# A two-layer encoder trunk on eight cores: one MLP chunk instead of two woven between the pooling tiles

## The chip, the cores and the metric

The kernel runs on the 8 cores of one Trainium2 chip. Every core runs the same program on its own rows and never talks to another. Each core has five engines with a queue each: TensorE (PE) for matmuls, VectorE (DVE), ScalarE (ACT), GpSimd (POOL), and SyncE (SP), which here only issues DMAs. An engine takes its instructions strictly in the order of the program and waits on semaphores that other engines raise. The metric is the device time in microseconds of the slowest core.

## The reference

Two layers with a residual stream x of width 1024. Layer 0 mixes by pooling, layer 1 by a gated depthwise convolution, and each is followed by an MLP with a squared ReLU:

```python
h = rmsnorm(x, norm_mix[0])                       # layer 0: four channel groups g, windows 2, 4, 8, 16
d_g = trailing_mean(h_g, window_g) - h_g
x = x + concat_g(d_g @ w_pool[g]) * pool_scale
a = relu(rmsnorm(x, norm_mlp[0]) @ w_up[0])       # D_FF = 4096
x = x + (a * a) @ w_down[0]
b, c, v = split(rmsnorm(x, norm_mix[1]) @ w_conv_in)   # layer 1
x = x + (b * causal_conv3(c * v)) @ w_conv_out
x = x + sqrelu_mlp(rmsnorm(x, norm_mlp[1]), w_up[1], w_down[1])
y = rmsnorm(x, norm_final)
```

The prompt has 16384 rows (2048 a core), the sample 32 streams of 64 rows (256 a core). The last 15 normalised rows of the pooling mixer and the last 2 gated rows of the convolution are outputs too.

## The kernel before

**Tiles.** A core holds x in its memory (`X`) as 18 tiles of 128 rows, tiles 0 to 15 for the prompt and 16 and 17 for the sample, and tile 18 (`HALO`), 2 rows ahead of its prompt part that the convolution needs. `hT` is the normalised x, transposed, in bf16.

**Chunks.** An MLP is cut into 8 chunks of 512 of its 4096 hidden columns, the convolution into 4. A chunk's weights fill one of two buffers `W[0]`, `W[1]` in 8 pieces, which DMA brings and POOL scales and casts (L933, L936). Chunk c uses buffer c % 2, and the pieces of chunk c + 2 follow when chunk c is done. `ITS` lists pairs (chunk, group of tiles), in the order in which they are worked on. A group is four tiles (0 to 3), the sample with the halo (4), or a half: two tiles (5 to 12, `HALVES`). For one pair, four `up` steps (L598: 8 matmuls with 256 columns for a half, 512 for a full group) give the hidden columns, ACT takes their ReLU to `r` (L709), DVE multiplies `r` by the PSUM value into `aT` (L825). Then two `down` steps for each tile (L610: 4 matmuls with 512 columns) give the output, which DVE adds to `X` (L832). The ups of one pair are woven with the downs of the pair before (`merged`).

**Pooling.** A loop over ticks in `plan` (L213) runs the pooling mixer, one tile a tick, in the order `POOL_ORDER` = 0 to 7, 18, 8 to 17. For a tile t the steps are, over four ticks:

- `pool_h`: ACT computes row statistics of x (L662, L665, L669), DVE scales x to bf16 (L769; L766 for tiles 16, 17)
- `pool_band`: PE multiplies by a band matrix (L552, L554; 16 matmuls, 128 and 16 columns), DVE and ACT each copy half to `dTs` (L801, L696)
- `pool_mix`: PE multiplies by `w_pool` (L573, 8 matmuls of 256 columns), DVE adds to `X` (L811, two halves)
- `norm`: ACT computes statistics of the new x (L662 again), POOL scales it to `hb` (L899)
- `turn`: PE transposes `hb` (L586, 8 of 128 columns), DVE copies it to `hT` (L815). The tile is now ready for the MLP.

In tick k (tile number k of the order) the program holds, in this order, `pool_h` of k + 2, `norm` of k - 1, `pool_band` of k + 1, some MLP steps, `pool_mix` of k, some MLP steps, `turn` of k - 1, some MLP steps. The variable `mlp` of L214 is the number of MLP steps in a tick, and `advance` hands out a third of it at each place, rounded. An `up` of tiles that are not all turned yet stops the handing out until they are (`ready`). What is left of `ITS` after the last tick follows as a plain row. Ticks 4 to 8 also hold the loads of X tiles 8 to 17, issued from ACT's queue, and ticks 4 to 7 the pieces of chunk 1.

All results of PE go round through eight PSUM banks, one for each step (two for `pool_band` and `pool_mix`), so that PE is at most eight banks ahead of DVE and ACT. All steps stand in one list, and each engine goes through that list and does its own part of each step. Nothing is rearranged afterwards.

Of the kernel before, what the change touches and what calls it, by code (L numbers as in the profile page):

```python
# [52 lines left out]
def _iterations():  # L53
    s = SAMPLE
    p = HALVES
    its = [(0, p[0]), (0, p[1]), (0, p[2]), (1, 0), (0, p[3]), (0, p[4]), (1, 1), (0, p[5]), (0, p[6]), (1, 2),
           (0, p[7]), (0, s), (1, 3), (1, s)]
    for ci in range(2, len(CHUNKS)):
        its += [(ci, g) for g in [s] + (HALVES if ci == len(CHUNKS) - 1 else [0, 1, 2, 3])]
    return its  # L60


ITS = _iterations()


# [23 lines left out]
def plan():  # L89
# [22 lines left out]
    def turn(e):  # L112
        seq.append(("turn",) + e)
        turned.add(e[:2])
# [77 lines left out]
    def advance(n):  # L192
        while n > 0 and ahead and (ahead[0][0] not in ("up", "cin") or ready(ahead[0])):
            emit(ahead.pop())
            ahead.extend([s for s in [next(work, None)] if s])
            n -= 1
# [4 lines left out]
    def normed(k):  # L201
        if 0 <= k < n:
            started.append(norm(POOL_ORDER[k], 1))

    def pieces(ci, *ks):
        seq.extend(("piece", ci, k) for k in ks)

    def xloads(*ts):
        seq.extend(("xload", t) for t in ts)
# [1 line left out]
    xloads(HALO, 0, 1)  # L211
    seq.append(("pool_h", HALO))
    for tick in range(-2, n + 2):  # L213
        mlp = 0 if tick < 3 else 4 if tick < 7 else 7  # L214
        if tick + 2 < n and POOL_ORDER[tick + 2] != HALO:
            seq.append(("pool_h", POOL_ORDER[tick + 2]))
        if -2 <= tick < 3:
            xloads(*[[2, 3], [4], [5], [6], [7]][tick + 2])
        normed(tick - 1)
        if 0 <= tick + 1 < n:  # L220
            seq.append(("pool_band", POOL_ORDER[tick + 1]))
        if tick == -1:
            seq.append(("pool_weights",))
        advance((mlp + 1) // 3)
        if 0 <= tick < n:
            seq.append(("pool_mix", POOL_ORDER[tick]))
        if tick == 0:
            seq.append(("pool_weights_s",))
        advance((mlp + 2) // 3)
        if 0 <= tick - 1 < n:  # L230
            turn(started.pop(0))
        advance(mlp // 3)
        if 0 <= tick + 1 < n and POOL_ORDER[tick + 1] in (15, 16, 17):
            seq.append(("npool", POOL_ORDER[tick + 1]))
        if 1 <= tick < 4:
            pieces(0, *[[0, 1], [2, 3, 4], [5, 6, 7]][tick - 1])
        if tick == 3:
            seq.append(("pool_state",))
        if 4 <= tick < 9:
            xloads(2 * tick, 2 * tick + 1)  # L240
        if 4 <= tick < 8:
            pieces(1, 2 * tick - 8, 2 * tick - 7)
# [74 lines left out]
def build_program():  # L317
# [88 lines left out]
    def bank(k):  # L406
        return ps[k % 8]

    seq = plan()
    C = Counts(seq)  # L410
    due = C.due
# [729 lines left out]
```

## Time and profile before

| | |
|---|---|
| time, 3 runs | 1551.33 us median (1390.16 to 1651.61) |
| the profiled execution's own time | 1392.05 us |
| its span (slowest core, core 6) | 1390.5 us |
| the other cores' spans | 1384.4 to 1387.6 us |
| PE busy | 1337.8 us (96%) |
| DVE busy | 873.9 us (63%) |
| ACT busy | 392.2 us (28%) |
| POOL busy | 299.9 us (22%) |
| chain that ended last | PE 92%; ACT 2%; DVE 2%; issue 1%; DMA 1%; POOL 1% |

The page is of one execution; times are counted from the span's start. The first matmul steps of the MLP run at 34.65 us. The pooling ticks last until about 185 us, and from there the rest of the program is chunks alone. "PEclk" is the clock that TensorE was granted, as a share of 2.4 GHz. A start column is the one to read for a step's price: a matmul's duration holds its pipeline's end, so that the next step starts before the one ahead of it has ended by its duration.

### The profile page before, as it was taken

What the parts mean: (1) busy time and instruction counts of PE and PEld (TensorE: products, weight loads), DVE (VectorE), ACT (ScalarE), POOL (GpSimd) and SP (SyncE); (2) the same over time, 40 slices, a digit from 0 to 9 for tenths busy, and PEclk for the clock granted to TensorE, in tenths of its full rate; (3) what the DMA queues carried; (4) which work ended last, traced back from release to release, by engine and by line L of the source; (5) the groups of instructions that cost most, each with busy time, mean ns of one, the idle gap of its engine ahead of it and who ended that gap; (6) DMA issues with size and microseconds to landing.
All of it is one profiled execution on the core that took longest, in us unless ns stands there. A gap on an engine that the chain in (4) does not pass through costs nothing.

```text
span 1390.5 us, 24611 instructions; the slowest of 8 cores (1384.4 to 1390.5 us)
## 1 busy us (share of the span) xinstructions
PE 1337.8 (96%) x7344; PEld 682.0 (49%) x7344; DVE 873.9 (63%) x1424; ACT 392.2 (28%) x881; POOL 299.9 (22%) x369
## 2 busy tenths in 40 slices
PE   3799999999999999999999999999999999999997
PEld 2555554444444444454545454544444444444464
DVE  5576765555555555667777776755555555555576
ACT  5454421111111111453222234511111111111155
POOL 2421123021110202343304022511112020201033
PEclk9899999999999999999999999999999999999999
DMA  9630035031312312212303021203122130302024
GB/s 296 208 103 2 7 107 170 1 122 31 91 60 63 89 33 77 63 46 77 96 27 122 1 68 55 93 32 120 50 73 87 36 122 1 122 18 74 1 107 167
DMA packets 30140, 108.40 MB, mean 78 GB/s; under 512 B 3849, under 2 KB 4105, under 8 KB 29890
## 3 DMA queue, kind: packets, MB, share of 16 engines
q1 hardware_dynamic: 27378, 97.27, 22.0%
q10 hardware_dynamic: 2640, 9.57, 2.2%
q8 instruction: 69, 1.13, 0.3%
q14 instruction: 53, 0.43, 0.1%
HBM read 97.04 MB, written 9.79 MB: 77 GB/s over the span
## 4 chain that ended last, share of the span: by engine, by line
PE 92%; ACT 2%; DVE 2%; issue 1%; DMA 1%; POOL 1%; ACTq 0%; DVEq 0%; POOLq 0%
PE ps L610 36%; PE ps L598 36%; PE ps L624 12%; PE ps L635 4%; PE ps L586 2%; ACT junk L662 1%; DMA X<-xin 1%; PE ps L573 1%; POOL hb L899 0%; DVE X L832 0%; POOL W L933 0%; ACT sd L665 0%; DVE hT L815 0%; PE ps L552 0%; DVE yb L854 0%
## 5 line engine op out<-in xcount | busy, mean ns | idle before, releaser
L610 PE MATMUL ps<-W,aT 128*128 128x512 bf16 x2368 | 571.1, 380 | 0.9 <-DVE aT L825 0.5
L598 PE MATMUL ps<-hT,W 128*128 128x512 bf16 (+2 forms) x2816 | 559.3, 341 | 8.3 <-DVE hT L815 7.7
L832 DVE TENSOR_TENSOR X<-ps,X 128x512 f32<-128x512 f32 (+1 forms) x736 | 480.2, 683 | 11.3 <-PE ps L610 10.9
L825 DVE TENSOR_TENSOR aT<-ps,r 128x512 bf16<-128x512 f32 (+2 forms) x352 | 209.1, 594 | 400.8 <-ACT r L709 395.8
L709 ACT ACTIVATE r<-ps 128x512 f32<-128x512 f32 (+2 forms) x352 | 182.2, 520 | 776.5 <-PE ps L598 743.2
L598 PEld LDWEIGHTS ps<-hT,W 128*128 128x128 bf16 x2816 | 272.9, 98 | 257.2 <-issue 13.4
L610 PEld LDWEIGHTS ps<-W,aT 128*128 128x128 bf16 x2368 | 227.6, 97 | 254.8 <-issue 6.6
L624 PE MATMUL ps<-hT,W 128*128 128x512 bf16 (+2 forms) x960 | 196.4, 360 | 2.4 <-DVE gT L862 2.4
L933 POOL TENSOR_SCALAR W<-stage,gcolsb 128x512 bf16<-128x512 f32 x120 | 82.6, 704 | 507.8 <-PE ps L598 415.6
L624 PEld LDWEIGHTS ps<-hT,W 128*128 128x128 bf16 x960 | 93.1, 98 | 100.3 <-issue 8.3
L899 POOL TENSOR_SCALAR hb<-X,rs 128x1024 bf16<-128x1024 f32 (+1 forms) x56 | 65.5, 1170 | 253.2 <-ACT rs L669 226.5
L662 ACT ACTIVATE junk<-X 128x1024 bf16<-128x1024 f32 (+2 forms) x93 | 97.4, 1047 | 15.1 <-DMA X<-xin 7.9
L936 POOL TENSOR_SCALAR W<-stage 128x1024 bf16<-128x1024 f32 x60 | 62.7, 1046 | 96.9 <-DMA stage<-wst 62.3
L942 POOL TENSOR_SCALAR W<-stage,gcolsb 128x256 bf16<-128x256 f32 x96 | 49.0, 530 | 119.2 <-PE ps L624 57.5
L635 PE MATMUL ps<-W,gT 128*128 128x512 bf16 x288 | 70.7, 379 | 0.0
L854 DVE SCALAR_TENSOR_TENSOR yb<-u,cwb,yb 128x512 f32<-128x512 f32 (+1 forms) x40 | 29.7, 743 | 38.1 <-ACT yb L735 38.1
L735 ACT ACTIVATE yb<-u,cwb 128x512 f32<-128x512 f32 (+1 forms) x40 | 27.2, 679 | 85.2 <-DVE u L849 85.2
L586 PE MATMUL ps<-identb,hb 128*128 128x128 bf16 (+1 forms) x448 | 34.4, 220 | 14.7 <-POOL hb L899 12.4
L586 PEld LDWEIGHTS ps<-identb,hb 128*128 128x128 bf16 (+1 forms) x448 | 28.9, 99 | 29.5 <-issue 20.6
L635 PEld LDWEIGHTS ps<-W,gT 128*128 128x128 bf16 x288 | 27.2, 97 | 29.4 <-issue 2.3
L815 DVE COPY hT<-ps 128x1024 bf16<-128x1024 bf16 (+1 forms) x56 | 37.2, 663 | 4.0 <-PE ps L586 3.9
L849 DVE TENSOR_TENSOR u<-ps,v_sb 128x512 f32<-128x512 f32 (+1 forms) x40 | 25.3, 633 | 14.8 <-PE ps L624 10.0
(58 smaller groups left out, 392.4 us busy)
## 6 DMA issues: line engine op xcount, KB each, us to landing
stage<-wst SPq DMA_DIRECT2D x152, 512.0 KB, 4.3
X<-xin ACTq DMA_DIRECT2D x18, 512.0 KB, 7.1
y<-yo SPq DMA_DIRECT2D x18, 512.0 KB, 2.7
X<-wst SPq DMA_DIRECT2D x8, 512.0 KB, 22.3
wpf<-w_pool SPq DMA_DIRECT2D x1, 1024.0 KB, 10.5
psbb<-psb SPq DMA_DIRECT2D x1, 512.0 KB, 12.9
gb0b<-gb SPq DMA_DIRECT2D x1, 512.0 KB, 25.0
gfinb<-gfin SPq DMA_DIRECT2D x1, 512.0 KB, 5.5
```

Source lines behind the costliest of these rows:

```text
L586: mm = e.transpose(out=to[:, d, 0:R], in_=hb[b][0:R, d * 128:(d + 1) * 128], identity=ident[0:R, 0:R])
L598: mm = e.matmul(bank(kp)[:, 0:n], w_up_of(ci % 2)[:, d, fb * 128:(fb + 1) * 128], hT[:, d, c0:c0 + n], start=d == 0, stop=d == 7)
L610: mm = e.matmul(bank(kp)[0:R, :], aT[it % 2][:, fb, off:off + R], w_down_of(ci % 2)[:, fb, dh * 512:(dh + 1) * 512], start=fb == 0, stop=f ...
L624: mm = e.matmul(bank(kp + x)[:, 0:n], w_cin_of(ci % 2)[:, sec, d, jj * 128:(jj + 1) * 128], hT[:, d, c0:c0 + n], start=d == 0, stop=d == 7)
L635: mm = e.matmul(bank(kp), gT[it % 2][:, jj, off:off + 128], w_cout_of(ci % 2)[:, jj, dh * 512:(dh + 1) * 512], start=jj == 0, stop=jj == 1)
L662: e.activation(out=junk[0:rows, :], in_=X[0:rows, t, :], func=AF.Square, accum_out=ss[0:rows, col:col + 1]).then_inc(act_st, 1)
L709: e.activation(out=r_sb[kr % 2][:, 0:n], in_=bank(kp)[:, 0:n], func=AF.Relu).then_inc(act_relu, 1)
L825: e.tensor_tensor(out=aT[it % 2][:, fb, 0:n], in0=bank(kp)[:, 0:n], in1=r_sb[kr % 2][:, 0:n], op=ALU.mult).then_inc(dve_ps, 1)
L832: e.tensor_tensor(out=x, in0=bank(kp)[0:R, :], in1=x, op=ALU.add).then_inc(dve_ps, 1)
L899: e.tensor_scalar(out=hb[b][0:R, :], in0=X[0:R, t, :], scalar1=rs[0:R, col:col + 1], scalar2=1.0, op0=ALU.mult, op1=ALU.mult).then_inc(poo ...
L933: op = e.tensor_scalar(out=w_up_of(ci % 2)[:, 2 * piece + a, :], in0=st[:, a * 512:(a + 1) * 512], scalar1=gcols[:, c:c + 1], scalar2=1.0, ...
L936: op = e.tensor_scalar(out=w_down_of(ci % 2)[:, piece - 4, :], in0=st, scalar1=1.0, scalar2=1.0, op0=ALU.mult, op1=ALU.mult)
```

## The change

The list of pairs and the number of steps a tick are changed, nothing else:

```diff
@@ -53,8 +53,7 @@
 def _iterations():
     s = SAMPLE
     p = HALVES
-    its = [(0, p[0]), (0, p[1]), (0, p[2]), (1, 0), (0, p[3]), (0, p[4]), (1, 1), (0, p[5]), (0, p[6]), (1, 2),
-           (0, p[7]), (0, s), (1, 3), (1, s)]
+    its = [(0, g) for g in p] + [(0, s), (1, 0), (1, 1), (1, 2), (1, 3), (1, s)]
     for ci in range(2, len(CHUNKS)):
         its += [(ci, g) for g in [s] + (HALVES if ci == len(CHUNKS) - 1 else [0, 1, 2, 3])]
     return its
@@ -211,7 +210,7 @@
     xloads(HALO, 0, 1)
     seq.append(("pool_h", HALO))
     for tick in range(-2, n + 2):
-        mlp = 0 if tick < 3 else 4 if tick < 7 else 7
+        mlp = 0 if tick < 3 else 5
         if tick + 2 < n and POOL_ORDER[tick + 2] != HALO:
             seq.append(("pool_h", POOL_ORDER[tick + 2]))
```

The pairs are the same ones, 108 in all, with the same matmuls. Three full groups of chunk 1, with 12 ups of 512 columns and 24 downs, leave the pooling ticks. They and the rest of chunk 1 stand behind the sample of chunk 0. From the first pair of chunk 2 on, both programs are alike. The line numbers behind the list are one lower in the new program.

First place: DVE's rows from just before the mix adds of tile 9 (L811, L810) to the first `aT` of the pair with tiles 8 and 9, the pair behind the halo tile. Its `turn` copies (L815, L814) are those of tiles 8 and 9. Before:

```order
L832 TENSOR_TENSOR X<-ps,X 128x512
L811 TENSOR_TENSOR X<-ps,X 128x512 x2
L832 TENSOR_TENSOR X<-ps,X 128x512
L825 TENSOR_TENSOR aT_49<-ps,r_52 128x256
L832 TENSOR_TENSOR X<-ps,X 128x512
L815 COPY hT<-ps 128x8x128
L832 TENSOR_TENSOR X<-ps,X 128x512
L769 TENSOR_SCALAR h_0_67<-X,rs 128x1024
L801 CAST dTs_74<-ps 128x512
L811 TENSOR_TENSOR X<-ps,X 128x512 x2
L815 COPY hT<-ps 128x8x128
L825 TENSOR_TENSOR aT_50<-ps,r_51 128x256
```

And of the change, at the same place:

```order
L831 TENSOR_TENSOR X<-ps,X 128x512
L810 TENSOR_TENSOR X<-ps,X 128x512 x2
L814 COPY hT<-ps 128x8x128
L768 TENSOR_SCALAR h_0_67<-X,rs 128x1024
L800 CAST dTs_74<-ps 128x512
L810 TENSOR_TENSOR X<-ps,X 128x512 x2
L814 COPY hT<-ps 128x8x128
L824 TENSOR_TENSOR aT_50<-ps,r_51 128x256
```

Between the mix adds of tile 9 (the first L811) and the copy of tile 8 stood two downs and an up, and a third down behind the copy; now nothing of the MLP stands between the mix of tile 9 and the first up of tiles 8 and 9.

Second place: two ticks further on, DVE's rows from the bf16 scaling of tile 14 (`h_2_69`) to that of tile 15 (`h_3_70`). Before:

```order
L769 TENSOR_SCALAR h_2_69<-X,rs 128x1024
L801 CAST dTs_74<-ps 128x512
L832 TENSOR_TENSOR X<-ps,X 128x512
L825 TENSOR_TENSOR aT_49<-ps,r_52 128x512
L811 TENSOR_TENSOR X<-ps,X 128x512 x2
L832 TENSOR_TENSOR X<-ps,X 128x512
L825 TENSOR_TENSOR aT_49<-ps,r_51 128x512
L832 TENSOR_TENSOR X<-ps,X 128x512
L815 COPY hT<-ps 128x8x128
L825 TENSOR_TENSOR aT_49<-ps,r_52 128x512
L832 TENSOR_TENSOR X<-ps,X 128x512
L769 TENSOR_SCALAR h_3_70<-X,rs 128x1024
```

Of the change:

```order
L768 TENSOR_SCALAR h_2_69<-X,rs 128x1024
L800 CAST dTs_74<-ps 128x512
L824 TENSOR_TENSOR aT_49<-ps,r_52 128x256
L831 TENSOR_TENSOR X<-ps,X 128x512
L810 TENSOR_TENSOR X<-ps,X 128x512 x2
L814 COPY hT<-ps 128x8x128
L824 TENSOR_TENSOR aT_50<-ps,r_51 128x256
L768 TENSOR_SCALAR h_3_70<-X,rs 128x1024
```

The tick held three ups of 512 columns and four downs; it now holds two ups of 256 columns and one down, and its last up (`aT_50`) is the first of a new pair and follows right behind the copy of the second of its two tiles.

## Rows read from the trace of the kernel before

**Rows 1.** The page's slices (40, each 34.8 us), tenths of busy time and clock
```profile
PE   3799999999999999999999999999999999999997
PEclk9899999999999999999999999999999999999999
```
**Rows 2.** Stretches: us, busy (x instructions) of each engine, PE clock, DMA share, GB/s
```profile
66.19:184.94 118.75, 110.34 (x841) 69.23 (x841) 86.41 (x145) 56.35 (x139) 19.41 (x16) 0.97 0.18 51
184.94:214.62 29.68, 29.68 (x168) 16.08 (x169) 16.93 (x29) 5.49 (x12) 9.58 (x12) 1.00 0.40 125
107.33:110.89 3.56, 3.56 (x17) 2.03 (x18) 0.43 (x2) 1.42 (x3) 0.00 (x0) 0.52 0.02 5
147.64:151.93 4.29, 4.29 (x29) 3.03 (x30) 1.79 (x3) 2.90 (x7) 0.00 (x0) 0.60 0.00 0
```
**Rows 3.** PE's waits, 66.19 to 214.62 us: total us, times, longest us
```profile
PE ps L598 <- DVE hT L815: 5.4, 3, 2.9
PE ps L586 <- DVE X L811: 1.8, 1, 1.8
PE ps L586 <- POOL hb L899: 1.2, 2, 0.9
```
**Rows 4.** Order of time, PE: start us, duration us, what, [idle before <- releaser]
```profile
72.73 0.61 PE L586 MATMUL ps<-identb,hb 128*128 128x128 bf16 x8 [0.87 <-POOL hb L899]
...
99.08 1.04 PE L598 MATMUL ps<-hT,W 128*128 128x256 bf16 x8
...
102.12 0.22 PE L552 MATMUL ps<-bandsb,h 128*128 128x128 bf16 x1
...
102.78 1.03 PE L573 MATMUL ps<-wp_p,dTs 128*128 128x256 bf16 x8
105.57 0.61 PE L586 MATMUL ps<-identb,hb 128*128 128x128 bf16 x8 [1.76 <-DVE X L811]
107.33 1.74 PE L598 MATMUL ps<-hT,W 128*128 128x256 bf16 x8 [1.15 <-DVE hT L815]
...
114.86 1.02 PE L610 MATMUL ps<-W,aT 128*128 128x512 bf16 x4
115.72 1.04 PE L598 MATMUL ps<-hT,W 128*128 128x256 bf16 x8
116.59 0.61 PE L586 MATMUL ps<-identb,hb 128*128 128x128 bf16 x8
117.04 1.03 PE L610 MATMUL ps<-W,aT 128*128 128x512 bf16 x4
...
147.64 1.11 PE L598 MATMUL ps<-hT,W 128*128 128x256 bf16 x8 [2.90 <-DVE hT L815]
```
**Rows 5.** The same view, ACT and POOL: from a ReLU to the next `hb`
```profile
66.36 0.38 ACT L709 ACTIVATE r<-ps 128x256 f32<-128x256 f32 x1 [3.61 <-PE ps L598]
...
100.21 0.38 ACT L709 ACTIVATE r<-ps 128x256 f32<-128x256 f32 x1 [2.89 <-PE ps L598]
100.49 1.05 ACT L662 ACTIVATE junk<-X 128x1024 bf16<-128x1024 f32 x1
...
102.22 1.04 ACT L662 ACTIVATE junk<-X 128x1024 bf16<-128x1024 f32 x1
...
104.20 1.12 POOL L899 TENSOR_SCALAR hb<-X,rs 128x1024 bf16<-128x1024 f32 x1 [5.91 <-ACT rs L669]
```
**Rows 6.** The same view, ACT and DVE: a copy to `hT`, then statistics to mix adds
```profile
106.29 0.69 DVE L815 COPY hT<-ps 128x1024 bf16<-128x1024 bf16 x1 [0.74 <-PE ps L586]
...
111.46 1.04 ACT L662 ACTIVATE junk<-X 128x1024 bf16<-128x1024 f32 x1
...
114.18 0.42 DVE L825 TENSOR_TENSOR aT<-ps,r 128x256 bf16<-128x256 f32 x1 [1.10 <-ACT r L709]
...
115.12 1.28 DVE L811 TENSOR_TENSOR X<-ps,X 128x512 f32<-128x512 f32 x2
...
116.31 0.41 DVE L825 TENSOR_TENSOR aT<-ps,r 128x256 bf16<-128x256 f32 x1
```

## The prediction, made before the changed kernel ran

> **What bounds the kernel now.** I read the page's slices first [rows 1]: PE is busy nine tenths and more in all slices but the first two and the last, at full clock. The view of stretches then parts the time [rows 2]. I cut it at 66.19 us, because up to there both programs give PE the same steps but for two or three swapped neighbours; at 184.94 us, where the sample's first up of chunk 0 starts and the pooling is over; and at 214.62 us, the first step of chunk 2, from where both programs are the same. Between 184.94 and 214.62 PE has no idle time at all. Between 66.19 and 184.94 it is busy for 110.34 of 118.75 us, so it waits 8.41 us. So PE bounds the whole, and inside the pooling a second thing bounds it in places: the waits view [rows 3] names the copy of a turned tile (DVE hT, 5.4 us in 3 waits) and POOL's `hb`. The reader is to see that these are waits for the pooling's chain, and that the other engines have room left in this stretch: DVE is busy 86.41 of the 118.75 us, 73%, against 16.93 of 29.68 behind it.
>
> The order of time gives what stands behind a wait [rows 4]. At 102.78 the mix of tile 10 runs; then PE waits 1.76 us, turns tile 9 at 105.57, waits 1.15 us more for the copy, and starts the first up of tiles 8 and 9 at 107.33, 1.76 us behind the turn. That up takes 1.74 us, double, and in the stretch from 107.33 to 110.89 the granted clock is 0.52, the 1.2 GHz level. Again at 147.64, behind an idle time of 2.90 us: 0.60 over 4.29 us [rows 2, 4]. The loss is 3.56 x 0.48 = 1.7 us and 4.29 x 0.40 = 1.7 us. So the pooling stretch costs 8.41 + 3.4 = 11.8 us more than its matmuls at full clock.
>
> **What the change does.** The sum of PE's work is the same. 12 ups of 512 columns and 24 downs move from the pooling ticks to behind them. They are what filled PE while the chain of a tile (statistics, `hb`, turn, copy) ran. The time changes by the difference of PE's waits and clock losses between 66.19 us and the first step of chunk 2, and by nothing else: 11.8 us before, and what follows, after.
>
> **Prices,** from start to start [rows 4]: up of 256 columns 0.87 us (115.72 to 116.59), mix the same (as many columns), down 0.86, turn 0.45, band 0.66 (102.12 to 102.78). ACT's side [rows 4, 5]: from an up's start to its ReLU 1.13 (99.08 to 100.21); from there to the start of the `norm` statistics 2.01 (the `pool_h` statistics of 1.73 stand between, to 102.22); from there to `hb` 1.98 and to the turn 3.35 (105.57). A ReLU is thus followed by a turn 5.36 us later, and 6.37 where the tick issues two X loads on ACT (66.36 to 72.73). DVE's side [rows 6]: from the `norm` statistics to the first `aT` product of the tick 2.72 (111.46 to 114.18), because the ReLU stands behind the statistics in ACT's queue; product and one down's add 0.94; the mix adds 1.19; from the copy's start to the dependent up 1.04 (106.29 to 107.33).
>
> **A pair of ticks after the change.** Chunk 0 alone supplies 8 steps for two tiles. `mlp = 5` cannot be met: in every second tick the handing out stops at the first up of the next pair, whose second tile is turned at that tick's end. Let the first up of a pair start at V. Tick one: up, band, down, up, mix, down, up: the last of these starts at V + 4.99 = T. The second tick's `norm` statistics start at T + 1.13 + 2.01 = T + 3.14. Its turn can start at T + 6.49; PE has only turn, down, band, up, down, mix in between and is through at T + 5.44. The next pair's first up needs the copy. By the turn that would be T + 6.49 + 1.76 = T + 8.25. By DVE's queue, where the copy stands behind the tick's product, down add and mix adds, it is T + 3.14 + 2.72 + 0.94 + 1.19 + 1.04 = T + 9.03. The later holds. So a pair lasts 4.99 + 9.03 = 14.02 us, with work of 2 x (0.66 + 0.87 + 0.45) + 4 x 0.87 + 4 x 0.86 = 10.88: **3.14 us of wait a pair**, where before the full groups' steps filled it.
>
> **The stops in order,** waits in us:
> - Turn of tile 6: its ReLU is the same, so it stays at 72.73, with one step less ahead of it: 0.87 + 0.87 = 1.74.
> - First up of tiles 6, 7: the last ReLU ahead runs at about 71.6, with X loads; statistics at 74.6, the up 5.89 later at 80.5; PE is through at 77.3: 3.2 less the turn, 2.75.
> - Halo turn: V + 1.13 + 6.37 = 88.0 with V = 80.5, PE through at 86.4: 1.6.
> - First up of tiles 8, 9: the tick has no MLP step at all. The mix of tile 9 ends at 92.4, its adds at about 93.7, turn of tile 9 at 97.05, up at 98.8; PE through at 94.4: 3.95. Before, the same stop cost 2.91.
> - Tiles 10, 11 and tiles 12, 13: 3.14 each.
> - Tiles 14, 15: DVE also has two `npool` products and dearer scalings there; they fit mostly into its waits, I take 3.5.
> - Turn of tile 17 and the sample's first up: 0.9 + 1.3 = 2.2.
>
> Together 22.0 us. Then the clock. Before, PE did nothing but a turn in the 3.68 us ahead of 107.33 and fell to 1.2 GHz; behind the third wait for the copy, 5.4 - 2.9 - 1.15 = 1.3 us ahead of 184.94, the clock stayed at 1.00 [rows 2, 3]. The new stops leave PE with nothing but a turn for 3.0 to 3.6 us, some 4.6 us at tiles 8, 9, so they resemble the first kind more. Each fall delays the last up of the next tick by 1.75 us (3.6 us at half speed) and nothing hides that, since statistics wait for that up. With n falls the change is 22.0 - 11.8 + 1.75 n = 10.2 + 1.75 n. There are six stops; the one at tiles 8, 9 is near certain, I choose n = 3: **+15.5 us**, 1392.05 + 15.5 = 1407.5.
>
> **Other parts.** The weights of chunk 2 wait for the end of chunk 0 and now have some 41 us more until they are used; there was no wait for them before either, since PE never waited from 184.94 to 214.62 [rows 2], so this brings nothing. The pieces of chunk 1 and the X loads stand in the same ticks as before and go by the same counts; chunk 1 is needed some 80 us later: nothing. The moved steps cost behind the pooling what they cost in any chunk, 12 x 1.73 + 24 x 0.86 = 41 us, with 1.73 for twice the columns, and PE waits for nothing there. The swapped steps before 66.19 us stand between the same waits for `hb` and change nothing; if that cover were gone, it is a step's 0.87 us.
>
> **Bounds.** Below: only tiles 8, 9 fall (n = 1: 11.95), the copy is never late behind DVE's queue (3 x 0.78 less), and the halo's and tile 17's turns are in time (2.5 less): +7. Above: all six fall (20.7), and DVE is later by a mix add pair of 1.2 us at each of five stops, as it was at 147.64, where the up waited 2.90 us behind DVE's queue: +27.
>
> **The rivals.**
> - *The clock falls at every stop.* The Trainium skill, TensorE: Matmul & The Clock Gate, section "HAM oscillation": where a burst of matmuls is shorter than the wait behind it, the clock falls in each wait and each burst starts cold. As a mechanism of this kernel: n = 6, +20.7, 1413. For it: both long stops of before fell. Against: bursts of 10.9 us lie between the waits.
> - *The stops are hidden.* The ticks are shorter, and so is the queue of DVE: its backlog made the 2.90 us wait at 147.64 and some of the 1.3 ahead of 184.94. If the chain follows PE closely, waits stay at about 8 to 12 us: 1388 to 1397. Against: the `norm` statistics start behind the last ReLU whatever the tick holds, 6.49 us of chain against 5.44 of work.
> - *Slower by over 2%.* The clock does not come back between the stops. From 80 us to the end of the pooling PE has some 57 us of work; at 1.2 GHz it takes 114, and no wait is left beside it. The sample's first up would be at 80.5 + 114 = 194.5 instead of about 157: +15.5 + 37 = 1445. It decides once some 10 to 11 stretches of 3.6 us run at 1.2 GHz rather than six. Against: before it was back at full after 3.56 and 4.29 us.
> - *Faster by over 2%.* There is only 11.8 us to win in the stretch, 0.8%, so this needs something outside it; nothing speaks for it.
>
> **Chances.** The forecast (3 falls, give or take one, 1403 to 1412) 0.5; every stop falls, or DVE later still, 1412 to 1420, 0.2; hidden, 0.18; slower by over 2%, 0.11; faster 0.01. The range, from a part of the hidden case to the upper bound, is 1396 to 1420. A measurement of this kernel tells about 2% from no change, 28 us here: faster 0.01, same 0.88, slower 0.11. The time is meant for an execution such as the profiled one, which is at the lowest of the three runs (1390.16); their median of 1551.33 is far above it, and the sum does not explain that.
>
> **What would show it.** PE's waits for `DVE hT` grow from 5.4 us to about 12, in six waits of 1.2 to 3 us, and those at turns from 1.8 + 1.2 to about 10; the sample's first up at about 157 us; slices 3 to 5 of PE at 7 or 8 instead of 9; first ups behind the stops at 1.74 us. The pairs last 14 us, 15.8 behind a fall. Wrong would be: pairs of 11 to 12 us (the chain is shorter than I make it), ups at 0.87 behind all stops (no falls), the clock at 0.5 through whole pairs, or a new wait behind the pooling, at the pieces of chunk 2.

## The result, and the profile after

The changed kernel took 1408.8 us (median of four executions; 1407.3 to 1409.8 in those used for the comparison), the kernel before 1389.8 and 1390.2 us. The ratio is **1.0128, with the interval [1.0108, 1.0148]**: slower by 1.3%, and far clearer than the interval's 0.2%. The profiled execution took 1407.33 us with a span of 1405.7 us, against 1392.05 and 1390.5 before: +15.3 us. The profiled execution of before is some 2 us above the others of that kernel, so by the medians the change costs 18 us. In some executions the cores of one die, or in some kernels below two neighbouring cores, ran longer at a lower mean clock (one of the changed kernel's four executions took 1540.2 us so; two cores at 0.97 cost about 20 us, in four of the ten executions of kernel 2 and in none of 40 of the kernel before), and the times below are of the other executions unless said.

The page of the changed kernel, its slices and the chain by engine:

```profile
PE   3778899999999999999999999999999999999997
PEclk9889999999999999999999999999999999999999
...
PE 90%; ACT 3%; DVE 3%; issue 2%; DMA 1%; POOL 1%; ACTq 0%; DVEq 0%; POOLq 0%
```

Beside [rows 1] slices 3 to 5 of PE fell from 9 to 7, 8 and 8; all later ones are as before. The view of stretches of the changed kernel (core 5, columns as in [rows 2]): first the three that part the time, cut where the first up of tiles 4 and 5, the sample's first up and the first step of chunk 2 start, then what follows each stop of PE:

```profile
63.28:158.77 95.49, 76.69 (x657) 53.37 (x657) 63.77 (x109) 49.63 (x127) 20.29 (x17) 0.89 0.22 67
158.77:229.89 71.12, 71.12 (x360) 34.76 (x361) 39.54 (x65) 12.65 (x24) 10.88 (x14) 1.00 0.20 60
229.89:1405.70 1175.81, 1160.84 (x6017) 569.03 (x6015) 731.85 (x1184) 297.78 (x652) 243.68 (x308) 0.99 0.22 69
...
63.28:68.50 5.22, 5.22 (x34) 3.38 (x35) 0.67 (x2) 2.45 (x6) 2.06 (x2) 0.67 0.87 271
79.42:85.50 6.08, 6.08 (x36) 4.05 (x37) 1.60 (x3) 3.29 (x8) 0.00 (x0) 0.50 0.50 132
100.69:106.00 5.31, 5.31 (x33) 3.45 (x34) 1.49 (x3) 3.07 (x8) 0.00 (x0) 0.51 0.00 0
117.17:122.00 4.83, 4.83 (x48) 3.71 (x49) 1.85 (x4) 3.33 (x9) 0.00 (x0) 1.00 0.00 0
131.64:136.00 4.36, 4.36 (x44) 3.61 (x45) 2.50 (x3) 2.96 (x7) 0.00 (x0) 1.00 0.04 9
146.12:150.50 4.38, 4.38 (x21) 2.68 (x22) 2.21 (x3) 1.92 (x5) 0.84 (x1) 0.61 0.03 7
```

Chunk 2 starts at 229.89 instead of 214.62 us, +15.27, and from there to the end both kernels take the same: 1175.81 us, and 1390.5 - 214.62 = 1175.88 before. So the whole loss lies ahead of chunk 2. In the pooling stretch PE idles 95.49 - 76.69 = 18.80 us, against 8.41 in the stretch of before [rows 2]. The clock falls behind four stops: 0.33 x 5.22 + 0.50 x 6.08 + 0.49 x 5.31 + 0.39 x 4.38 = 9.1 us, against 3.4 before. The four stretches are cut where the clock is back at full.

PE's waits of the changed kernel, 60 to 230 us, beside [rows 3]:

```profile
PE ps L597 <- DVE hT L814: 11.1, 7, 1.9
PE ps L585 <- POOL hb L898: 5.7, 5, 2.9
PE ps L585 <- DVE aT L824: 2.5, 4, 0.9
PE ps L585 <- DVE X L831: 1.3, 1, 1.3
```

Its order of time, PE at each stop, and the other engines in the tick from 107 to 119 us:

```profile
60.84 0.61 PE L585 MATMUL ps<-identb,hb 128*128 128x128 bf16 x8
63.28 1.03 PE L597 MATMUL ps<-hT,W 128*128 128x256 bf16 x8 [1.83 <-DVE hT L814]
...
79.42 1.87 PE L597 MATMUL ps<-hT,W 128*128 128x256 bf16 x8 [1.34 <-DVE hT L814]
...
98.78 0.76 PE L585 MATMUL ps<-identb,hb 128*128 128x128 bf16 x8 [2.92 <-POOL hb L898]
100.69 1.86 PE L597 MATMUL ps<-hT,W 128*128 128x256 bf16 x8 [1.16 <-DVE hT L814]
...
108.13 1.04 PE L597 MATMUL ps<-hT,W 128*128 128x256 bf16 x8
...
111.27 1.04 ACT L661 ACTIVATE junk<-X 128x1024 bf16<-128x1024 f32 x1
...
113.25 1.12 POOL L898 TENSOR_SCALAR hb<-X,rs 128x1024 bf16<-128x1024 f32 x1 [5.49 <-ACT rs L668]
...
114.00 0.42 DVE L824 TENSOR_TENSOR aT<-ps,r 128x256 bf16<-128x256 f32 x1 [1.10 <-ACT r L708]
...
114.62 0.61 PE L585 MATMUL ps<-identb,hb 128*128 128x128 bf16 x8 [0.89 <-DVE aT L824]
114.94 1.28 DVE L810 TENSOR_TENSOR X<-ps,X 128x512 f32<-128x512 f32 x2
116.13 0.68 DVE L814 COPY hT<-ps 128x1024 bf16<-128x1024 bf16 x1
117.17 1.03 PE L597 MATMUL ps<-hT,W 128*128 128x256 bf16 x8 [1.94 <-DVE hT L814]
...
131.64 1.03 PE L597 MATMUL ps<-hT,W 128*128 128x256 bf16 x8 [1.84 <-DVE hT L814]
...
146.12 1.18 PE L597 MATMUL ps<-hT,W 128*128 128x256 bf16 x8 [1.84 <-DVE hT L814]
```

With T = 108.13, the last up of the first tick, the turn stands at T + 6.49 and the next pair's up at T + 9.04; the prediction had T + 6.49 and T + 9.03. The route is visible: the product at 114.00 starts 2.73 behind the statistics at 111.27, a down add and the mix adds follow, and only at 116.13 does DVE copy the turned tile, 0.9 us after the turn ended. In the next two pairs the last up of the first tick starts at 122.16 and 136.88 us, and the next pair's up follows at T + 9.48 and T + 9.24. The pairs last 16.48 (behind a fall), 14.47 and 14.48 us.

Where the clock falls differs from core to core of one execution. The first up of tiles 8 and 9 runs at half clock for all or a part of its length on every core; in the 5 us behind the first up of tiles 10, 11 the clock falls on cores 1 and 6, behind that of tiles 12, 13 on 1, 4 and 6, behind that of tiles 14, 15 on the other five. The sample's first up starts between 153.9 and 159.9 us on the eight cores (181.3 to 184.9 before), and the slowest core counts.

### The profile page after: what moved, and what is told of

Its sections match the earlier page's. It is cut to its first block, busy times and chain, and to the rows that moved or that the text cites. A ratio compares the mean times of both kernels' runs of the same rounds, so it can differ in the third digit from the quotient of the medians.

```text
span 1405.7 us, 24611 instructions; the slowest of 8 cores (1398.4 to 1405.7 us)
## 1 busy us (share of the span) xinstructions
PE 1343.4 (96%) x7344; PEld 683.4 (49%) x7344; DVE 871.6 (62%) x1424; ACT 392.8 (28%) x881; POOL 299.1 (21%) x369
## 4 chain that ended last, share of the span: by engine, by line
PE 90%; ACT 3%; DVE 3%; issue 2%; DMA 1%; POOL 1%; ACTq 0%; DVEq 0%; POOLq 0%
PE ps L609 36%; PE ps L597 35%; PE ps L623 12%; PE ps L634 4%; ACT junk L661 2%; PE ps L585 1%; DMA X<-xin 1%; DVE X L831 1%; POOL hb L898 1%; ACT sd L664 0%; PE ps L572 0%; DVE hT L814 0%; DVE X L810 0%; PE ps L551 0%; DVE yb L853 0%
## 5 line engine op out<-in xcount | busy, mean ns | idle before, releaser
L661 ACT ACTIVATE junk<-X 128x1024 bf16<-128x1024 f32 (+2 forms) x93 | 97.4, 1048 | 17.5 <-DMA X<-xin 8.1
L814 DVE COPY hT<-ps 128x1024 bf16<-128x1024 bf16 (+1 forms) x56 | 37.0, 661 | 4.5 <-PE ps L585 4.5
L848 DVE TENSOR_TENSOR u<-ps,v_sb 128x512 f32<-128x512 f32 (+1 forms) x40 | 25.3, 632 | 16.1 <-PE ps L623 11.2
```

The source lines that it names most:

```text
L661: e.activation(out=junk[0:rows, :], in_=X[0:rows, t, :], func=AF.Square, accum_out=ss[0:rows, col:col + 1]).then_inc(act_st, 1)
```

## The experiments

Theory: PE waits for the chain of the last tile of each pair, because chunk 0 alone leaves too few ready steps; some of the stops also cost clock. Rivals: the pace of five steps a tick does it and not the order; the clock does nearly all of it; the chain can be shortened by a better order in ACT's queue. All kernels were timed beside the kernel before on the same chip (its medians there: 1390.1, 1390.7 and 1390.9 us). The diffs are against the changed kernel unless said.

**1. The old pace with the new order.**

```diff
-        mlp = 0 if tick < 3 else 5
+        mlp = 0 if tick < 3 else 4 if tick < 7 else 7
```

> The changed order of pairs with the old pace, 4 and then 7 MLP steps a tick. My theory (the waits are the pooling's chain, laid bare because chunk 0 alone has 8 steps for two tiles): the pace can't help, it only moves the 8 steps into every second tick, so each pair's stop looks like the one at tiles 8 and 9: the last up of a pair at V + 6.72, turn at V + 13.2, next first up at V + 15.0 instead of 14.0, PE with nothing but a turn for some 4.5 us and so at 1.2 GHz behind every stop: 3 us of waits and 2 to 3 more falls of 1.75 us, so 1411 to 1416. The rival (the pace of 5 is what lost the time): 1390 to 1398.

Measured: 1416.0 us, ratio 1.0192 [1.0176, 1.0208], at the upper end of what was expected. Its waits, 60 to 235 us:

```profile
PE ps L585 <- POOL hb L898: 16.9, 7, 3.7
PE ps L597 <- DVE hT L814: 8.2, 7, 1.3
```

The pairs last 16.6 and 17.0 us. With seven steps allowed in a tick the supply is used up sooner, and the waits move from the copy to `hb`: 16.9 against 5.7 us.

**2. The new pace with the old order** (against the kernel before).

```diff
-        mlp = 0 if tick < 3 else 4 if tick < 7 else 7
+        mlp = 0 if tick < 3 else 5
```

> The old order of pairs with the new pace, 5 MLP steps a tick. My theory: three groups of chunk 1 are still woven in, so there is a reserve of steps; a tick has 2.0 us of pooling work and five steps of 0.87 or 1.73, about 7.5 us, against a chain of 6.5 to 7 us a tick, so PE waits a little at most: 1388 to 1396. The rival (the pace lost the time): 1403 to 1410.

Measured: 1383.4 to 1385.0 us in five executions and 1401.0 to 1405.4 in four; the median of all ten is 1393.0, and the ratio, which holds some of the longer ones, 0.9999 [0.9954, 1.0044]. Its waits, 60 to 235 us:

```profile
PE ps L586 <- POOL hb L899: 2.5, 2, 2.3
PE ps L598 <- DVE hT L815: 1.8, 1, 1.8
PE ps L586 <- DVE X L811: 0.7, 1, 0.7
PE ps L586 <- DVE dTs L801: 0.7, 1, 0.7
PE ps L586 <- DVE aT L825: 0.5, 1, 0.5
```

6.2 us of waits, where the kernel before has 9.8 in the same stretch, and a time some 6 us under the kernel before in the five shorter executions, below what I had written. Why four others took longer is not known, so the 6 us are not a gain in every execution. So the pace is not the cause. The two parts of the change go against each other: the order alone costs 1408 - 1384 = 24 us at the new pace and 1416 - 1390 = 26 at the old, and the pace gives 6 to 8 back.

**3. One group of chunk 1 left among the pooling tiles.**

```diff
-    its = [(0, g) for g in p] + [(0, s), (1, 0), (1, 1), (1, 2), (1, 3), (1, s)]
+    its = [(0, g) for g in p[:3]] + [(1, 0)] + [(0, g) for g in p[3:]] + [(0, s), (1, 1), (1, 2), (1, 3), (1, s)]
```

> The changed order with one full group of chunk 1 (tiles 0 to 3) put back to its old place, pace 5. My theory: its 4 ups and 8 downs, 13.8 us of work, fill the halo's tick and the stop at tiles 8, 9, which cost 1.6 + 3.95 us of wait and one fall of the clock, and leave the later pairs as they are: 1400 to 1404. A rival in which the loss comes from the later pairs or from behind the pooling: 1406 to 1408.

Measured: 1392.8 us, ratio 1.0040 [1.0009, 1.0070]. Missed: one group in three brings back 16 of the 19 us. PE in the order of time has no stop between 76 and 107 us; the waits at 107.92 and 117.72 are 0.7 to 0.8 us, and a stop as long as in the changed kernel comes only at

```profile
131.55 1.87 PE L597 MATMUL ps<-hT,W 128*128 128x256 bf16 x8 [1.94 <-DVE hT L814]
```

I had credited the group with the stop at which it stands. But its twelve steps (13.8 us of PE's work) are always ready, and a reserve of them lasts over several stops: each takes only what it lacks. PE's waits from 60 to 235 us are 12.8 us, against 20.6 in the changed kernel, and the mean clock from 60 to 230 us is 0.98 against 0.94, so the 16 us are about one half waits and the other mostly falls; one of these, behind the first up of tiles 4, 5, lies ahead of the group and can't be its doing. That the stops return only when the group is used up shows the mechanism of the theory, with its size misjudged.

**4. The same group later,** after tiles 10, 11.

```diff
-    its = [(0, g) for g in p] + [(0, s), (1, 0), (1, 1), (1, 2), (1, 3), (1, s)]
+    its = [(0, g) for g in p[:6]] + [(1, 2)] + [(0, g) for g in p[6:]] + [(0, s), (1, 0), (1, 1), (1, 3), (1, s)]
```

> The changed order with one full group of chunk 1 (tiles 8 to 11) put back, ahead of the half with tiles 12, 13, pace 5; the mirror of the kernel with one group early. Theory after that kernel: a group's 13.8 us of steps is a reserve, and every stop behind its place is filled until the ticks have used it up, none ahead of it. So the stops at tiles 6, 7 and 8, 9 with their falls stay as in the changed kernel, and those ahead of the ups of tiles 12, 13, of tiles 14, 15 and of the sample go, 7.0 us of waits and 1.6 us of clock: 1398 to 1401. The rival (any one group is enough, wherever it stands): 1391 to 1394.

Measured: 1396.3 us in the profiled execution, with spans of 1389.6 to 1394.8 us. The other four took 1411.0 to 1412.8, by two neighbouring cores each; their other six cores have spans of 1389.3 to 1397.0 us (ratio of all 1.0155 [1.0137, 1.0173]). So the time rests on one execution, and it lies between the theory's range and the rival's; what decides is the order of time:

```profile
98.10 1.01 PE L585 MATMUL ps<-identb,hb 128*128 128x128 bf16 x8 [2.92 <-POOL hb L898]
100.27 1.86 PE L597 MATMUL ps<-hT,W 128*128 128x256 bf16 x8 [1.16 <-DVE hT L814]
...
116.47 1.03 PE L597 MATMUL ps<-hT,W 128*128 128x256 bf16 x8 [1.94 <-DVE hT L814]
```

The stops ahead of the group are there as in the changed kernel, and behind it, from 122.96 us on, only 0.33 us at the turn ahead of the sample's first up is left. The place decides which stops are covered; the long one at tiles 8, 9 stays here, and it is the dearest.

**5. Statistics for `hb` first in ACT's queue** (against the changed kernel).

```diff
+        if tick >= 4:
+            normed(tick - 1)
         if tick + 2 < n and POOL_ORDER[tick + 2] != HALO:
             seq.append(("pool_h", POOL_ORDER[tick + 2]))
...
-        normed(tick - 1)
+        if tick < 4:
+            normed(tick - 1)
```

> The changed kernel with the norm step put ahead of the pool_h step in each tick from 4 on, so that ACT takes the statistics of the tile that is to be turned first. If the way over the turn (ReLU, statistics, hb, turn) sets the next pair's first up, a pair gets 0.5 to 0.8 us shorter: 1402 to 1405. If, as I have it, the copy behind DVE's queue sets it, the norm statistics must also wait for the mix adds, about 1 us later than ACT is free, and everything behind them in ACT's queue, the next ReLU among them, gets later by that: pairs of 15 instead of 14 us, 1410 to 1413.

Measured: 1421.8 us, ratio 1.0230 [1.0211, 1.0248]. The direction was right, the size far short. In its profile:

```profile
PE ps L600 <- DVE hT L817: 20.8, 7, 4.8
PE ps L588 <- POOL hb L901: 7.3, 5, 4.1
...
117.19 1.06 ACT L664 ACTIVATE junk<-X 128x1024 bf16<-128x1024 f32 x1 [0.64 <-DVE X L813]
```

The statistics that stand first now wait for the mix adds on DVE, with the ReLU and the statistics of `pool_h` queued behind them on ACT; the next up comes at T + 10.31 and the pairs last 17.7 and 17.5 us. An operation moved ahead in an in-order queue takes its wait along.

**6. Shorter statistics.** 256 of the 1024 columns are squared for the `norm` and `pool_h` statistics of the later tiles; the normalization is then left incomplete.

```diff
+            nc_ = 256 if ni <= 1 and t >= 5 else D
-            e.activation(out=junk[0:rows, :], in_=X[0:rows, t, :], func=AF.Square,
+            e.activation(out=junk[0:rows, 0:nc_], in_=X[0:rows, t, 0:nc_], func=AF.Square,
```

> The changed kernel with the statistics of the pooling and of the first norm, from tile 5 on, taken over 256 of the 1024 columns (the sum over the other 768 is left out, so the scale of a row is another). If ACT's two statistics ahead of the next ReLU carry the pair, as the prediction has it, each gets about 0.75 us shorter, the norm statistics start at T + 2.4 (bound by the mix adds), the turn at T + 5.4 and the next first up at T + 7.5 instead of T + 9.03: pairs of 12.4 us, PE with nothing but a turn for 2 us, stops at tiles 6, 7 and at the halo nearly gone, some 11 us of waits and 2 to 4 falls less: 1391 to 1397. If the pairs are set by something else (PSUM banks, the semaphores' own delays, POOL), they stay at 14 us: 1404 to 1408.

Measured: 1401.0 us, ratio 1.0073 [1.0056, 1.0091]: 8 us less than the changed kernel, half of what was expected. The pairs' steps got shorter, if less than expected in the later ones (the next up at T + 7.77, T + 8.26 and T + 8.64, expected 7.5, where the changed kernel has 9.04, 9.48 and 9.24; the second pair lasts 13.25 us, the third 15.53 with a fall). The early stops did not:

```profile
74.91 1.04 POOL L936 TENSOR_SCALAR W<-stage 128x1024 bf16<-128x1024 f32 x1 [1.73 <-DMA stage<-wst]
75.93 1.12 POOL L899 TENSOR_SCALAR hb<-X,rs 128x1024 bf16<-128x1024 f32 x1
...
77.30 1.01 PE L585 MATMUL ps<-identb,hb 128*128 128x128 bf16 x8 [3.95 <-POOL hb L899]
```

Here POOL is late by itself, its `hb` standing behind pieces of chunk 1 whose transfers have to land first; the falls at that stop and at tiles 8, 9 stayed. So the ACT part of the chain is causal for the pairs, and not the only thing behind the early stops.

**7. One down less ahead of the turn's copy** in the second tick of three pairs: the down add that DVE has ahead of the mix adds and the copy goes behind them.

```diff
-        advance((mlp + 1) // 3)
+        late = 0 <= tick < n and POOL_ORDER[tick] in (12, 14, 16)
+        advance(1 if late else (mlp + 1) // 3)
...
-        advance((mlp + 2) // 3)
+        advance(0 if late else (mlp + 2) // 3)
...
-        advance(mlp // 3)
+        advance(2 if late else mlp // 3)
```

> The changed kernel with one down moved in the ticks of tiles 12, 14 and 16, from ahead of the mix to behind the turn, ahead of the next pair's first up. If the copy behind DVE's queue sets that up, as I have it, the copy starts one add (0.60 us) earlier, and a pair lasts 13.4 instead of 14.0 us; the down also parts the stretch in which PE does nothing but a turn, so the fall behind the third of these stops, 1.6 us, may go: 1403 to 1406. If the way over hb and the turn sets it, the pairs stay at 14.0 us and only the fall can change: 1405.5 to 1408.

Measured: 1399.7 to 1402.2 us in three executions and 1415.1 in a fourth, ratio of the four 1.0102 [1.0049, 1.0155]; the three lie below the expected range. Behind T = 105.88 the turn is at T + 6.49, unchanged, and the up at

```profile
114.32 1.03 PE L598 MATMUL ps<-hT,W 128*128 128x256 bf16 x8 [0.48 <-DVE hT L815]
```

which is T + 8.44 (T + 8.43 by the prediction's prices without the down add, 0.60 us). That the last leg goes by DVE's queue is thereby shown. The pairs last 13.88 instead of 14.47 us. The time fell by more than three times 0.59 us: the clock is 1.00 in the 5 us behind the first up of each of these three pairs on all eight cores, where the changed kernel loses it behind ten of the 24, so a stop that is 0.6 us shorter and has a down in it also kept its clock; which of the two did it is not shown. On the slowest core the fall at tiles 6, 7 is gone as well, ahead of anything the edit touches.

**8. PE kept busy with matmuls that nothing reads,** three of 512 columns ahead of the wait for `hb` and six behind the turn.

```diff
+                if ni == 1 and t >= 5 and seq[i + 1][0] == "up" and seq[i + 1][2] == 0:
+                    wait_bank(kp)
+                    for _ in range(3):
+                        e.matmul(bank(kp), ident, bands[:, 0:512], start=True, stop=True)
                 e.wait_ge(pool_hb, due("hb", ("norm", t, ni, b)))
...
+                if fb == 0 and seq[i - 1][0] == "turn" and it < 15:
+                    wait_bank(kp)
+                    for _ in range(6):
+                        e.matmul(bank(kp), ident, bands[:, 0:512], start=True, stop=True)
                 if fb == 0:
```

> The changed kernel with 9 more matmuls (128x512, constants, into the PSUM bank that the next step overwrites) at each stop in the pooling: 3 ahead of the wait for hb of the turn that a first up follows, 6 behind that turn ahead of the wait for the copy. They compute nothing that is kept. My theory (a third of the loss is the clock, which falls where PE does nothing but a turn in a stop): the up behind each stop takes 0.87 us, no stretch behind one has a clock of 0.5 to 0.7, the waits stay, some 8 us of falls come back less 0.2 us a stop where the fill is longer than the wait: 1399 to 1403. The rival (the clock doesn't go by that, or the fill delays turns as much as it brings): 1407 to 1411.

Measured: 1403.2 us, ratio 1.0088 [1.0070, 1.0106], 5 us under the changed kernel. Stretches of its slowest core behind the stops:

```profile
67.92:72.00 4.08, 4.03 (x38) 2.99 (x38) 0.42 (x1) 1.88 (x5) 0.17 (x1) 1.00 0.79 222
82.71:87.00 4.29, 4.22 (x45) 3.46 (x46) 0.65 (x2) 2.43 (x6) 0.00 (x0) 1.00 0.47 143
101.89:106.00 4.11, 4.11 (x37) 3.05 (x36) 0.42 (x1) 1.91 (x6) 0.00 (x0) 0.77 0.00 0
```

The clock stays at 1.00 where it fell to 0.67 and 0.50; only at tiles 8, 9, the longest stop, does it still fall here, to 0.77. The waits are still there (PE works through them), so of the 18 us lost some 5 to 6 are clock and the rest is the chain.

**9. The same filling in the kernel before.**

> The kernel before with the matmuls that keep PE busy at its own stops. Its two falls cost 1.7 us each by the granted clock; the one behind tiles 8, 9 has such a stop, the one at tiles 12, 13 has downs and one up around it and also gets the 9 matmuls. If the falls are what they seem, 2 to 3.5 us come back: 1386.5 to 1389 against 1390. If the fill costs as much as it brings: 1390 to 1391.

Measured: 1391.7 us, ratio 1.0008 [0.9998, 1.0019]: nothing, where 2 to 4 us were expected. Its order of time:

```profile
49.03 1.01 PE L590 MATMUL ps<-identb,hb 128*128 128x128 bf16 x8 [3.94 <-POOL hb L907]
49.84 2.76 PE L600 MATMUL ps<-bandsb,identb 128*128 128x512 bf16 x6
52.40 1.91 PE L606 MATMUL ps<-hT,W 128*128 128x256 bf16 x8
...
110.47 1.03 PE L606 MATMUL ps<-hT,W 128*128 128x256 bf16 x8
```

The up at 110.47 does run at full clock (1.74 at 107.33 in [rows 4]). But at 49.03 the clock is already low, the six matmuls take 2.6 us instead of 1.3, and they hold the up back: 3.37 us behind its turn, where it follows 2.17 us behind in the trace of before (47.31 to 49.48). Filling placed where the clock has already fallen costs time, 1.2 us here. Both falls of [rows 2] are gone and yet nothing is won; where the rest of what they cost went was not followed up.

**10. Both, 7 and 8.**

> The changed kernel with both the matmuls that keep PE busy at the stops and the down moved behind the turn. If the two work on different parts (the clock, and the wait of the pairs), the sum of the parts without the falls both remove: the filling alone gave 1403, the moved down shortens three pairs by 0.60 us, 1.8 in all: 1400 to 1402. If the moved down had its gain by falls of the clock alone, nothing is left of it here: 1402 to 1404.

Measured: 1403.5 us, ratio 1.0090 [1.0073, 1.0108], no better than the filling alone. On core 1 the stretch from the first up of tiles 8, 9 to the sample's is 54.15 us with the filling (97.42 to 151.57) and 52.36 with both (95.05 to 147.41): the 1.8 us of three shorter pairs are there. In the time of the slowest core they don't show: three executions spread over 1401.9 to 1403.5 us with the filling, four over 1401.3 to 1404.7 with both, and that is as wide as the effect.

**11. The best order and pace with the filling:** kernel 2 with the filling of 8.

> The old order of pairs with pace 5, as in the kernel that ran at 1383 us, plus the matmuls that keep PE busy at its stops. One such stop is left (first up of tiles 4, 5, 1.8 us), and the clock of the stretch from 72 to 100 us is 0.94 there, 1.7 us at most to win: 1381 to 1384, or 1383 to 1385 if the fall has another cause.

Measured: 1382.8 to 1387.5 us, ratio **0.9960 [0.9944, 0.9976]**: faster than the kernel before and some 24 us (1384.3 against 1408.8) under the changed one. It is not below the 1383.4 to 1385.0 of kernel 2, so the gain is the pace's and the filling brings nothing.

## Why the prediction was right and wrong

**The outcome it named was wrong.** It gave 88% to no change that can be told, by the sentence that a measurement of this kernel tells about 2% from no change. The executions of these two kernels agree within about 3 us each and the interval is [1.0108, 1.0148]; the prediction's own sum, +15.5 us of 1392, is 1.1%, five times the interval's half width of 0.2%. With the forecast and the case of every fall both above +10 us, the chance that belonged to slower was that of these cases and of the one beyond 2%: 0.5 + 0.2 + 0.11, some 0.8. The failing step is that bound, not the mechanism of the pair. That the number, 1407.5 us, lies within 1.5 us of the time is in part luck: it stands on an execution of before that was 2 us long (the change is 18 us by the medians, not 15.5), and two of its terms are off in opposite ways.

**The pair of ticks held.** 14.02 us was forecast; 14.47 and 14.48 were measured, as the up came at T + 9.48 and T + 9.24 in these two; in the pair behind the fall the turn came at T + 6.49 and the up at T + 9.04, as forecast. Experiment 7 took a down add out of the last leg and moved the up by 0.60 us, as the DVE route says; experiment 6 shortened the ACT part and moved it by 1.27 us in the same pair.

**Waits, 22.0 us, came out at 18.8.** The turn of tile 6 waited 0.62 instead of 1.74 us and the halo's turn at 88.21 did not wait (1.6 forecast); the long stop at tiles 8, 9 was 2.92 + 1.16 (3.95 forecast), and tiles 14, 15 lacked 0.57 + 1.84 (3.5 forecast).

**The clock, 3 x 1.75 us, came out at 9.1** in the slowest core: three of the six stops priced fell, as the sum had it, and a fourth ahead of them; they cost not 1.75 each but 1.7, 3.0, 2.6 and 1.7. The half clock lasted up to 6 us and not 3.6. Which stops fall is not the property of a stop that the sum made of it, since the cores of one execution differ. The two wrong sizes, -3.2 and +3.9, nearly cancel.

**"The swapped steps before 66.19 us change nothing" failed.** Order of time of the kernel before, PE around the turn of tile 5:

```profile
61.23 1.04 PE L598 MATMUL ps<-hT,W 128*128 128x256 bf16 x8
62.10 1.02 PE L610 MATMUL ps<-W,aT 128*128 128x512 bf16 x4
63.47 0.61 PE L586 MATMUL ps<-identb,hb 128*128 128x128 bf16 x8 [0.34 <-DVE aT L825]
65.23 1.03 PE L598 MATMUL ps<-hT,W 128*128 128x256 bf16 x8 [1.15 <-DVE hT L815]
```

This up and this down stood ahead of the turn; now they stand behind it. So the turn came at 60.84, but the up followed 2.44 us behind it instead of 1.76, PE waited 1.83 us for the copy, and the clock fell behind it (0.67 over 5.22 us): the first of the four. The gain of the earlier turn is a loan: the two steps, 1.73 us, are done later. That closes the account of the stretch from this up to chunk 2: 166.61 us against 214.62 - 65.23 = 149.39, +17.2; waits 18.8 and clock 9.1 less the 11.8 of before are +16.1, the two steps 1.7, and the sum is 0.6 us too high. The start 1.95 us earlier gives the +15.27 at chunk 2.

**Nothing behind the pooling changed,** as forecast: 1175.88 and 1175.81 us, with no wait at the pieces of chunk 2, and between 158.77 and 229.89 PE had no idle time. PE bounds there, so the earlier weights bring nothing.

**The rivals.** The stops were not hidden (1388 to 1397): waits more than doubled. The clock did not stay low: it was at 1.00 in the stretches at 117.17 and 131.64. "Every stop falls" is refuted as well: those two kept their clock on the slowest core. The Trainium skill, TensorE: Matmul & The Clock Gate, section "HAM oscillation", has the clock fall where a burst of matmuls is shorter than the wait behind it. In this trace the bursts between the long stops lasted 11 to 13 us against stops of 2.4 to 4.8, and four of them still lost the clock at or near their start; each had it back inside the burst, and keeping PE busy removed most of the falls for 5 us of 1408.

**What it left out** is that the change has two parts. The sum priced them together and came out right; apart they are +24 to +26 and -6 to -8 us, which experiments 1 and 2 showed and which would have pointed at the better kernel.

## What to carry to other kernels

Ready work that is woven into a stage bound by a chain is its cover: price its removal by the chain's length less the work that is left in a period, each engine's queue ahead of the last leg included (9.03 us against 5.44 here, and not the 8.25 of the turn alone). A small reserve of ready steps goes far, since each stop takes only what it lacks: one group in three brought back 16 of 19 us, about half of it waits (20.6 to 12.8 us) and most of the rest the clock. Set the pace by the supply before touching the order, time the two parts of a change apart, and compare a forecast with the interval that the executions of this kernel allow before calling it no change.

## What the runs showed of the hardware that was not expected

The granted clock fell to its 1.2 GHz level behind stops in which PE did a turn and otherwise waited, but not behind each of them and not on each core, and the length of the stop did not decide. On core 5 of the changed kernel the stops from the end of the step ahead of the turn to the up were 2.4, 3.3, 4.8 and 3.0 us where the clock fell (at 63.28, 79.42, 100.69 and 146.12) and 3.4 and 3.3 us where it stayed (at 117.17 and 131.64). Stops 0.6 us shorter, with a down in them, kept it at tiles 10 to 15 on all eight cores (0 falls of 24, against 10 of 24). Behind a fall the low level lasted up to 6 us (0.50 over 6.08), and extra matmuls issued there run at that level too, 2.76 us for six, and delay what they were to help.
